# Inverse square roots of the scan as a power on GpSimd, and modulation rows turned a slot later

## What was changed

Both roots become `pow(x, -0.5)` on GpSimd, in a loop over the slots in its own program. VectorE reads the group's variance out of PSUM with one more operation (`var_read`) and uses the root in slot t = 5 in place of t = 4. ScalarE's square of the output waits for the tile before's `var_sum`. The same is done for the sample's short scan. In `fill_plan` the modulation rows stand two slots apart (four in the last pair, before three), each turned two slots after its sum in place of one, and the projections before them get fewer slots. Left out of the diff: names of steps, and step numbers of the sample's scan on TensorE.

```diff
--- before
+++ after
@@ -311,7 +311,7 @@
 
 
 N16 = N_PAIR * TS
-SAMPLE_FIRST, SAMPLE_STEPS = (N_PAIR - 1) * TILE_LAG * N_TILE + 2, 26
+SAMPLE_FIRST, SAMPLE_STEPS = (N_PAIR - 1) * TILE_LAG * N_TILE + 2, 27
 
 
 def slots():
@@ -332,17 +332,17 @@
 
     plan, period = {}, TILE_LAG * N_TILE
     for j in range(N_PAIR - 1):
-        first, last = (period * j if j else -TILE_LAG), period * (j + 1) - TILE_LAG
+        first, last = (period * j if j else -TILE_LAG), period * (j + 1) - 2 * ADA_PAIR - 1
         steps = [("z", j + 1, *divmod(i, KT)) for i in range(3 * len(CHUNKS) * KT)]
         for s in range(first, last):
             plan[s] = steps[len(steps) * (s - first) // (last - first):len(steps) * (s + 1 - first) // (last - first)]
-        for s, n in enumerate(ada_batch(j), last):
-            plan.setdefault(s, []).append(("ada", n, 0, 0))
-            plan.setdefault(s + 1, []).append(("turn", n, 0, 0))
+        for i, n in enumerate(ada_batch(j)):
+            plan.setdefault(last + 2 * i, []).append(("ada", n, 0, 0))
+            plan.setdefault(last + 2 * i + 2, []).append(("turn", n, 0, 0))
     for i, n in enumerate(ada_batch(N_PAIR - 1)):
-        s = period * (N_PAIR - 1) + 3 * i + 1
+        s = period * (N_PAIR - 1) + 4 * i + 1
         plan.setdefault(s, []).append(("ada", n, 0, 0))
-        plan.setdefault(s + 1, []).append(("turn", n, 0, 0))
+        plan.setdefault(s + 2, []).append(("turn", n, 0, 0))
     return plan
 
 
@@ -494,6 +494,7 @@
         self.few_rows = self.msk4[:, 1, TS - 1:N16:TS]
         self.half = xo[:, 1024:1026]
         self.kac = xo[:, 1026:1030]
+        self.power = xo[:, 1030:1031]
         r = Region(self.Z[:, 0, :, :].rearrange("p i t -> p (i t)"), 3 * T)
         self.fewM = r.take(4, P, parts=N16)
         self.fewKB = r.take(2, N_PAIR, P, parts=N16)
@@ -707,11 +708,30 @@
         do(nc.gpsimd.iota(m.pidx[:, :], [[0, 1]], base=0, channel_multiplier=1, allow_small_or_imprecise_dtypes=True))
         do(nc.gpsimd.memset(m.eps[:, 0:1], EPS))
         do(nc.gpsimd.memset(m.eps[:, 1:2], GN_EPS))
+        do(nc.gpsimd.memset(m.power, -0.5))
         do(nc.gpsimd.memset(m.eps[:, 2:3], LN_SCALE / 2), ("masks",))
 
 
         pool.wait_ge(*when("h_ready", 0, 0))
         dma(m.SOUT[:, 1, :].rearrange("p (h k) -> p h k", k=C64), a["state_wkv"][0].rearrange("h v k -> v h k"), ("s0_in",))
+
+        def inverse_root(ap, *steps):
+
+            do(nc.gpsimd.tensor_tensor(ap, ap, m.power.to_broadcast(list(ap.shape)), ALU.pow), *steps)
+
+        for _, _, _, prep, post, step in slots():
+            if prep and prep[1] == 2:
+                pool.wait_ge(*when("kk_clamped", prep[0]))
+                inverse_root(m.RN, ("kk_norm", prep[0]))
+            if post and post[1] == 3:
+                pool.wait_ge(*when("var_read", post[0]))
+                inverse_root(m.RV, ("gn_std", post[0]))
+            if step == 2:
+                pool.wait_ge(*when("few_clamped"))
+                inverse_root(m.few_rn, ("few_norm",))
+            if step == 22:
+                pool.wait_ge(*when("few_var_read"))
+                inverse_root(m.few_rv, ("few_std",))
         pool.wait_ge(*when("few_out_copied"))
         dma(o["s_wkv"][0].rearrange("h v k -> v h k"), m.SOUT[:, 1, :].rearrange("p (h k) -> p h k", k=C64), ("sout_out",))
 
@@ -2116,17 +2136,19 @@
 
 def vector_rwkv_post(led, m, V_, g, t):
 
-    ve, tt, stt = (V_[x] for x in ("ve", "tt", "stt"))
+    ve, tt, ts, stt = (V_[x] for x in ("ve", "tt", "ts", "stt"))
     when, around, QO = led.when, m.banks[:, 5, :], m.QO[:, g % 2, :]
     j, _, cols = place(g)
     if t == 1:
         ve.wait_ge(*when("mean_sum", g))
         stt(QO, around[:, 0:P], -1.0 / C64, QO, ALU.mult, ALU.add, ("centered", g))
-    elif t == 4:
+    elif t == 3:
+        ve.wait_ge(*when("var_sum", g))
+        ts(m.RV, around[:, P:2 * P], 1.0 / C64, ALU.mult, GN_EPS, ALU.add, steps=[("var_read", g)])
+    elif t == 5:
         ve.wait_ge(*when("gn_std", g))
-        tt(QO, QO, m.RV, ALU.mult, ("qn_used", g))
+        tt(QO, QO, m.RV, ALU.mult)
         stt(QO, QO, m.vec("rwkv_lnx_w", j), m.BON[:, g % 4, :], ALU.mult, ALU.add)
-    elif t == 5:
         ve.wait_ge(*when("gate_sum", g))
         stt(m.mT[:, j, cols], QO, m.vec("rwkv_lnx_b", j), around[:, 3 * P:4 * P], ALU.add, ALU.mult, ("mix_tile", g),
             *([("rwkv_done",)] if g == N_ALL - 1 else []))
@@ -2169,6 +2191,7 @@
         tt(m.few_bon, bank[:, N16:2 * N16], m.few_v, M)
         cp(m.few_s, bank[:, 64:64 + N_PAIR * C64].rearrange("p (j v) -> p j v", j=N_PAIR))
     elif step == 4:
+        ve.wait_ge(*when("few_exp"))
         ve.wait_ge(*when("few_norm"))
         tt(m.few_kn, m.few_kn, m.few_rn, M)
         tt(four(m.few_kr[:, 0, :]), four(m.few_kn), E1[:, :, 0:TS], M)
@@ -2219,14 +2242,17 @@
         tt(m.few_s1, m.few_s1, bank[:, 0:N_PAIR * C64].rearrange("p (j v) -> p j v", j=N_PAIR), A)
         stt(m.few_qo, bank[:, 256:256 + N16], -1.0 / C64, m.few_qo, M, A)
         tt(m.few_sq, m.few_qo, m.few_qo, M, ("few_square",))
-    elif step == 23:
+    elif step == 22:
+        ve.wait_ge(*when("few_var"))
+        ts(m.few_rv, bank[:, 0:N16], 1.0 / C64, M, GN_EPS, A, steps=[("few_var_read",)])
+    elif step == 24:
         ve.wait_ge(*when("few_std"))
         tt(m.few_qo, m.few_qo, m.few_rv, M)
         tt(four(m.few_qo), four(m.few_qo), per_pair("rwkv_lnx_w"), M)
         tt(four(m.few_qo), four(m.few_qo), per_pair("rwkv_lnx_b"), A)
         tt(m.few_qo, m.few_qo, m.few_bon, A)
         tt(m.mT[:, 0:N_PAIR, TP:T], four(m.few_qo), four(bank[:, N16:2 * N16]), M, ("few_mixed",))
-    elif step == 25:
+    elif step == 26:
         ve.wait_ge(*when("few_out"))
         cp(m.SOUT[:, 1, :], bank[0:C64, :], ("few_out_copied",))
 
@@ -2709,7 +2735,7 @@
             if prep:
                 scalar_rwkv_prep(ac, led, m, act, *prep)
             if post:
-                scalar_rwkv_post(ac, led, m, act, *post, prep)
+                scalar_rwkv_post(ac, led, m, act, *post)
             if step is not None:
                 scalar_few(ac, led, m, act, step)
             fill(late)
@@ -3022,26 +3048,16 @@
             ac.wait_ge(*when("rw_free", g - 3))
         act(m.E1[:, g % 3, :, 1:C64 + 1], m.Lc.rearrange("p (c t) -> p c t", c=2), ACT.Exp, scale=-DECAY)
         act(m.E2, m.Lc, ACT.Exp, ("e_l", g), scale=DECAY)
-    elif r == 3:
-        ac.wait_ge(*when("kk_clamped", g))
-        act(m.RN, m.RN, ACT.Ln, scale=KK_SCALE)
-        act(m.RN, m.RN, ACT.Exp, ("kk_norm", g), scale=-0.5, bias=m.eps[:, 2:3])
-
-
-def scalar_rwkv_post(ac, led, m, act, g, t, prep):
+
+
+def scalar_rwkv_post(ac, led, m, act, g, t):
 
     when = led.when
     if t == 1:
         ac.wait_ge(*when("centered", g))
+        if g:
+            ac.wait_ge(*when("var_sum", g - 1))
         act(m.SQo, m.QO[:, g % 2, :], ACT.Square, ("qo_sq", g))
-    elif t == 3:
-        if prep:
-            ac.wait_ge(*when("kk_clamped", prep[0]))
-        if g:
-            ac.wait_ge(*when("qn_used", g - 1))
-        ac.wait_ge(*when("var_sum", g))
-        act(m.RV, m.banks[:, 5, P:2 * P], ACT.Ln, ("var_read", g), scale=1.0 / C64, bias=m.eps[:, 1:2])
-        act(m.RV, m.RV, ACT.Exp, ("gn_std", g), scale=-0.5)
 
 
 def scalar_few(ac, led, m, act, step):
@@ -3053,14 +3069,6 @@
         ac.wait_ge(*when("few_lc"))
         act(m.few_e1[:, :, 1:TS + 1], lc, ACT.Exp, scale=-DECAY)
         act(m.few_e2, m.few_lc, ACT.Exp, ("few_exp",), scale=DECAY)
-    elif step == 3:
-        ac.wait_ge(*when("few_clamped"))
-        act(m.few_rn, m.few_rn, ACT.Ln, scale=KK_SCALE)
-        act(m.few_rn, m.few_rn, ACT.Exp, ("few_norm",), scale=-0.5, bias=m.eps[:, 2:3])
-    elif step == 22:
-        ac.wait_ge(*when("few_var"))
-        act(m.few_rv, bank[:, 0:N16], ACT.Ln, scale=1.0 / C64, bias=m.eps[:, 1:2])
-        act(m.few_rv, m.few_rv, ACT.Exp, ("few_std",), scale=-0.5)
 
 
 def scalar_sample_attention(nc, ac, led, m, act, cp):
```

More of the change, by code:

```diff
@@ L206 @@
     "prep": "prep_lc prep_sq prep_am e_l rk_ready kk_sum kk_clamped kk_norm bonus_sum bon prep_done",
-    "post": "mean_sum centered qo_sq var_sum var_read gn_std qn_used gate_sum mix_tile",
+    "post": "mean_sum centered qo_sq var_sum var_read gn_std gate_sum mix_tile",
     "few": "few_sums few_lc few_exp few_clamped few_norm few_ready few_turned few_copied few_grams few_masked few_d2 few_d2_copied "
-           "few_d4 few_f few_xy few_xy_copied few_zq few_zq_copied few_du few_du_copied few_state few_square few_var few_std "
+           "few_d4 few_f few_xy few_xy_copied few_zq few_zq_copied few_du few_du_copied few_state few_square few_var few_var_read few_std "
            "few_gate few_mixed few_out few_out_copied",
@@ L1440, in tensor_few @@
         last.then_inc(*sig("pe", ("few_var",)))
-    elif step == 24:
+    elif step == 25:
         pe.wait_ge(*when("few_mixed"))
```

## The program it belongs to

```python
kk = heads(k * W['rwkv_k_k'])
kk = kk / jnp.maximum(jnp.sqrt(jnp.sum(kk * kk, axis=-1, keepdims=True)), 1e-12)
...
s_last, o = lax.scan(step, s0.astype(F32), xs)
mu = jnp.mean(o, axis=-1, keepdims=True)
var = jnp.mean(jnp.square(o - mu), axis=-1, keepdims=True)
on = ((o - mu) * lax.rsqrt(var + GN_EPS)).reshape(B_, T, D_A)
on = on * W['rwkv_lnx_w'] + W['rwkv_lnx_b']
...
mod = cond @ W['w_ada'][layer] + W['b_ada'][layer]      # modulation rows
```

## Where the time went without the edit

| | before |
|---|---|
| time, median of 3 (us) | 2806.6 (2803.8 to 2960.2) |
| the profiled execution: time / span of its slowest core (us) | 2801.0 / 2799.3 |
| busy share of the span: PE / PEld / DVE / ACT / POOL | 83 / 72 / 45 / 32 / 3% |
| share of the chain of waits: PE / DVE / ACT | 61 / 14 / 10% |
| ACT_TABLE_LOAD on ACT | 151, 193.7 us |

### Profiler output for the unedited kernel

One profiled execution on the slowest core, in us unless ns is written; L12 is line 12 of the kernel. 1 busy time (PEld: TensorE's weight loads), 2 busy tenths in 40 slices (PEclk: granted clock), 3 DMA queues, 4 the chain that ended last, 5 costly groups with the idle time before them and its releaser, 6 DMA issues.

```text
span 2799.3 us, 46883 instructions; the slowest of 8 cores (2782.6 to 2799.3 us)
## 1 busy us (share of the span) xinstructions
PE 2333.0 (83%) x19789; PEld 2008.1 (72%) x19789; DVE 1257.5 (45%) x2539; ACT 900.1 (32%) x1600; POOL 70.9 (3%) x128
## 2 busy tenths in 40 slices
PE   4887777777867669786898999999999899977696
PEld 2555545545545558775798999999999899855596
DVE  2215435535534434787335545454545660054311
ACT  2435545545544542121315121212121242132101
POOL 1000000000000011000000000000000000012100
PEclk8889878879966679788998999999999999988798
DMA  7200030030132211200210111010101010033594
GB/s 236 77 31 2 16 99 2 17 99 2 36 117 91 78 29 35 77 1 31 91 46 31 56 35 61 31 61 31 61 31 61 30 46 16 31 113 121 188 288 142
DMA packets 150293, 185.17 MB, mean 66 GB/s; under 512 B 4426, under 2 KB 138961, under 8 KB 149828
## 3 DMA queue, kind: packets, MB, share of 16 engines
q1 hardware_dynamic: 142568, 161.54, 18.3%
q0 software_dynamic: 6624, 19.99, 2.2%
q10 hardware_dynamic: 892, 0.65, 0.1%
HBM read 176.01 MB, written 6.14 MB: 65 GB/s over the span
## 4 chain that ended last, share of the span: by engine, by line
PE 61%; DVE 14%; ACT 10%; issue 6%; DMA 1%; POOL 0%; DVEq 0%; ACTq 0%; another core or an unknown queue 0%; POOLq 0%
PE banks L800 59%; ACT L2535 3%; DVE work L1659 3%; DVE x_buffer L1665 2%; DVE mix_buffer L1659 2%; ACT mix_buffer L2535 2%; PE banks L804 2%; DVE w_lo L1659 1%; ACT work L2538 1%; DVE work L1665 1%; ACT work L2535 1%; DVE work L1668 1%; DVE mix_buffer L1665 1%; DVE mix_buffer L2432 1%; ACT h_buffer L2535 1%
## 5 line engine op out<-in xcount | busy, mean ns | idle before, releaser
L1665 DVE SCALAR_TENSOR_TENSOR x_buffer<-banks,modT,x_buffer 128x684 f32<-128x684 f32 (+2 forms) x408 | 234.4, 575 | 135.9 <-PE banks L800 124.4
L800 PE MATMUL banks<-h_buffer,weight_ring 128*128 128x342 f32 (+1 forms) x672 | 260.8, 519 | 9.3 <-ACT h_buffer L2535 7.4
L800 PE MATMUL banks<-work 64*64 64x64 f32 (+7 forms) x3192 | 218.6, 279 | 58.2 <-DVE work L1659 37.3
L800 PE MATMUL banks<-h_hi,w_hi 128*128 128x342 f32 (+1 forms) x1152 | 246.6, 322 | 22.4 <-DVE h_lo L1659 19.6
L1659 DVE TENSOR_TENSOR work<-work 128x128 f32<-128x128 f32 (+6 forms) x247 | 133.8, 542 | 280.4 <-ACT work L2535 273.3
L800 PEld LDWEIGHTS banks<-work 64*64 64x64 f32 (+4 forms) x3192 | 164.6, 161 | 114.8 <-DVE work L1659 57.0
L800 PE MATMUL banks<-h_lo,w_hi 128*128 128x342 f32 (+1 forms) x1152 | 245.9, 322 | 0.0
L800 PE MATMUL banks<-h_hi,w_lo 128*128 128x342 f32 (+1 forms) x1152 | 245.9, 322 | 0.0
L2535 ACT ACT_TABLE_LOAD x151 | 193.7, 1283 | 67.9 <-PE banks L800 27.5
L800 PEld LDWEIGHTS banks<-h_hi,w_hi 128*128 128x128 f32 x1152 | 195.3, 190 | 25.7 <-issue 25.7
L800 PEld LDWEIGHTS banks<-h_hi,w_lo 128*128 128x128 f32 x1152 | 195.6, 190 | 0.0
(11 more groups left out here) (280 smaller groups left out, 3748.6 us busy)
## 6 DMA issues: line engine op xcount, KB each, us to landing
weight_ring<-in_w_ada SPq DMA_DIRECT2D x48, 1024.0 KB, 5.6
weight_ring<-in_w_up SPq DMA_DIRECT2D x32, 1024.0 KB, 5.9
weight_ring<-in_w_down SPq DMA_DIRECT2D x32, 1024.0 KB, 5.7
weight_ring<-in_diff_w_qkv SPq DMA_DIRECT2D x12, 1024.0 KB, 5.0
weight_ring<-in_w_out SPq DMA_DIRECT2D x8, 1024.0 KB, 7.7
weight_ring<-in_w_in_ab SPq DMA_DIRECT2D x12, 512.0 KB, 4.9
x_spill<-x_buffer SPq DMA_DIRECT2D x1, 4112.0 KB, 24.1
x_buffer<-x_spill SPq DMA_DIRECT2D x1, 4112.0 KB, 13.7
```

Source lines behind the costliest of these rows:

```text
L800: return nc.tensor.matmul(out, lhsT, rhs, start=start, stop=stop)
L1665: do(v.scalar_tensor_tensor(out=out, in0=x, scalar=s, in1=y, op0=o1, op1=o2), *steps)
```

## Timing with the edit

The edit cost 34.9% of the run time.

| | before | after |
|---|---|---|
| time, median of 4 (us) | 2805.2 (2802.6 to 2960.2) | 3784.7 (3783.1 to 3785.5) |
| span of the profiled core (us) | 2799.3 | 3783.8 |
| busy us: PE / DVE / ACT / POOL | 2333 / 1258 / 900 / 71 | 2304 / 1272 / 685 / 1404 |
| share of the chain of waits: PE / DVE / ACT / POOL | 61 / 14 / 10 / 0% | 46 / 11 / 3 / 35% |
| the scan's stretch, from the first tile's start to the last one's (195 to 985, 195 to 1880 us): mean granted clock, PE busy (us) | 0.80, 592.6 of 790 | 0.64, 559.8 of 1685 |

The changed kernel takes 1.3495 times as long (95% interval 1.3469 to 1.3522), 980 us more.

The account below looks back on a forecast made before the run. It took no engine as full: short hand-offs between TensorE, VectorE and ScalarE in one fixed order set the scan's end. Gains of 96 - 10 + 30, about 115 us, gave 2690 us, with 2635 to 2795 us 8 times in 10.

Parts of the forecast that it names:

- the price of the power: GpSimd in the scan: two powers of 128x128 a tile, each taken at up to 2.4 us; nearest row 305 ns.
- the slower case that was named: Scan: a power of 6.1 us makes the pair 12.2 us, VectorE waits 3.8 us more a tile, about 2925 us.
- The condition: GpSimd's two powers, issued in one slot and wanted two slots later, stay hidden while the pair takes under some 5 us.
- The chain on ScalarE: Scan: without the roots' table loads and activations, two slots shrink from 8.4 to 5.5 us, 96 us over 32 tiles.
- TensorE's own work: Scan: TensorE's instructions and two stages' copies come up behind the removed loads, leaving a gain of 3 us a tile.
- The plan: Modulation rows: later turns and a freer ScalarE return some 30 us of TensorE's 66.6 us of waits for them.
- The scan: Where the change acts: 32 tiles of seven slots, about 700 us of the span.

## Afterwards

### Why the prediction was wrong

The kernel became slower by 980 us (2805.2 to 3784.7) because a power on GpSimd takes 20.7 us for 128x128, and two of them stand one behind the other in nearly every tile of the scan (29 pairs and six single ones), where VectorE's other work in the slots between ends after 3.9 us. With both powers replaced by multiplications of the same shape, on the same engine and with the same waits (0.42 us each, roots left out), the kernel took 2592.0 us in place of 3784.7: these 1193 us are the power's duration, with what follows from it, and the rest of the change saves 209 us.

Point by point:

- **The failed step: the price of the power.** The prediction took a power at up to 2.4 us, since the nearest row of GpSimd at 128x128, an affine select, took 305 ns. It is 20.7 us, 68 times that select and 49 times the multiplication. The row bounded nothing from above: the same instruction took 0.42 us as a multiplication and 20.7 us as a power, so the time of one operation is no price for another. Even the slower case that was named, 6.1 us and 2925 us, had three tenths of the true price, and slower by over 2% got a chance of 0.16. This one number should have made both the range and the chances wide.
- **The condition was right.** It said that the pair stays hidden only while it takes under some 5 us, as both are issued in one slot and wanted two slots later, and that what it takes beyond 8.4 us, its own estimate of the two slots as they were, is added to each of 32 tiles. The first figure holds: against the kernel with two multiplications the pair is 40.6 us longer and the tile 35.7 us (18.6 to 54.2), so 5.0 us are hidden. By the second, 41.5 us for the pair give 33.1 us a tile and 1059 us, and with the plan's 79 us taken off 2801 + 1059 - 79 = 3781 us, where 3784.7 was measured. That is close in part by luck: for 31 tile periods rule and plan give 33.1 x 31 - 79 = 947 us, and 894 us were measured, while another 90 us came behind the last tile's start, where the last five powers stand (103.7 us). But it shows that the price was what was missing.
- **The chain on ScalarE was right, its gain too small.** The prediction gave 96 us for the freed table loads and activations and took 10 us off for the operation that VectorE gains. With multiplications and the old plan the kernel took 2656.6 us in one run, 145 us less than before, in place of 86, and by core 7 of the profiled execution 167 us less (2799.3 to 2632.8). The tile went from 25.4 to 20.2 us, 5.2 us, where 3 us less 0.3 were forecast. The estimate that TensorE's own work would come up behind the loads and eat more than half came from no row, and that work itself became shorter: on that core the 31 tile periods lost 162 us, of which 57 are TensorE's busy time (592.6 to 535.7, the granted clock 0.80 to 0.88) and 46 its waits for modulation rows (81.0 to 35.1), which a freer ScalarE cut without the new plan. The loads went from 151 to 19, 132 fewer, where about 128 were forecast.
- **The plan was under-priced.** 30 us were forecast for the modulation rows. Alone on the kernel before it gave 79 us (some 55 to 92 by the 95% interval), and 42 to 65 us once the roots had left ScalarE. Alone it took TensorE's waits for these rows in the scan from 81.0 to 23.4 us; its other waits grew by 13 us, and its busy time fell by 42 us, from 592.6 to 550.7, the clock from 0.80 to 0.85.
- **The scan is longer than was counted.** From the first tile's start to the last one's (195 to 982 us, not from 290 on) it is 787 us and 25.4 us a tile, not 700 us in all; the sum by tiles was not touched by that.
- **The clock does not account for the loss.** The granted clock of the scan fell from 0.80 to 0.64 of full speed, where TensorE now stood for 1090 us in 33 waits for VectorE (39.8 us the longest). Yet its matmuls were busy for 559.8 us there, less than the 592.6 before, and VectorE's waits for TensorE fell from 260 to 186 us. Against the kernel with two multiplications (503.5 us busy, clock 0.93) the low clock may hold up to 56 of the 1193 us.

Two places of the Trainium skill bear on this. "GPSIMD Engine Reference", section 3.1, gives an add of two tensors as about 2.6 cycles an element and 4497 ns for 2048 columns; by its per-element figure at 1.2 GHz, 128 columns come to an estimate of 277 ns before the cost of dispatch. The multiplication's 419 ns agrees with that, with 142 ns left for the dispatch; the power, 20.7 us for the same two operands, is far above it, so the time goes into the function and not into reading the operands. "ScalarE: Activation LUTs", section "What ACT_TABLE_LOAD costs", gives 1283 ns for a load, which this case's rows show too, and about 2.66 us with a drain for each switch. In the trace before, a logarithm starts at 659.82 us, 0.01 us after its load ended, and the next load at 660.21, 0.02 us after the logarithm, so here the measurement of 1.28 us a switch decides.

It was not tried whether the power is as slow in its form with a constant, or whether it depends on the data.

### What to carry to other kernels

An idle engine is only worth its price for the operation at hand: without a row of that very operation, leave a wide range, and compute first how long it may take before it shows (here 4 to 5 us for both, with two slots of other work to cover them). Two results that are made on one engine and wanted in one slot are to be priced as a sum. When a change bundles a bad move with good ones, price them apart: here the plan of the modulation rows, alone, makes the kernel 2.6% faster (2.0 to 3.3% by the 95% interval).

### What the runs showed of the hardware

- A power on GpSimd took 20.7 us for 128x128 and 2.90 us for 128x16, float32. A line through the two sizes gives an estimate of 159 ns for each column of 128 partitions and some 350 ns as a fixed part. A multiplication of 128x128 in the same instruction took 0.42 us, so the cost is the function's.
- While GpSimd was inside a power for 41.5 of 56.1 us, VectorE's operations in those stretches mostly kept their durations: a copy or a sum of 128x128 took 0.29 us beside it and before the change. One did not: the first that uses the key's root (`SCALAR_TENSOR_TENSOR mix_buffer<-work,vecT,mix_buffer`, 128x128) took 0.50 us (mean of 32) in place of the 0.35 before. It starts just as GpSimd begins the group's operation (1052.99 and 1052.97 us), and took 0.50 us also where that is a multiplication, but 0.35 with two multiplications, where it starts later. What slows it is open.
- TensorE's mean granted clock in the scan's stretch was 0.64 of full speed with two powers a tile, 0.70 with one, 0.80 before, 0.85 with the new plan alone, 0.88 with the multiplications and the old plan, and 0.93 with the multiplications and the new one; TensorE was busy for 33, 49, 75, 78, 85 and 87% of it. These are means: no stretch stood at one of the two levels, 1.2 or 2.4 GHz (0.5 or 1 of full speed), throughout. The scan's matmuls were busy for 503.5 us in the last case and for 592.6 us before, so in these kernels fewer waits came with less busy time as well. With the plan alone TensorE was busy 41.9 us less in the scan and waited 44.7 us less in all, and the scan's 31 tile periods became 84.6 us shorter.
